# A decoder step on eight cores: another order for VectorE's sums and residuals at the two places where the blocks of the feed-forward network meet their output projection

**Profiler page.** How to read it: one execution, slowest core, us unless ns; L and a number is a source line. 1 busy time by engine, 2 the same in 40 slices (tenths; PEclk the granted TensorE clock), 3 DMA queues, 4 the chain that set the end, 5 groups by cost and what they waited for, 6 DMA issues and landing times.

```text
span 1796.1 us, 36418 instructions; the slowest of 8 cores (1778.1 to 1796.1 us)
## 1 busy us (share of the span) xinstructions
PE 1711.8 (95%) x13500; PEld 1260.3 (70%) x13500; DVE 984.1 (55%) x2050; ACT 380.4 (21%) x777; POOL 127.5 (7%) x189
## 2 busy tenths in 40 slices
PE   3598999999999999999999999999999999999997
PEld 1355565466777777756678887887888778888764
DVE  0501733055655555434675656876666687666567
ACT  4334201321121221112531111001111100111122
POOL 0100101010000001000000000000000000000100
PEclk8689999999999999999999999999999999999999
DMA  9999897096677766793837773447544444745525
GB/s 259 158 163 145 141 155 141 1 163 117 105 131 130 126 118 118 131 221 107 142 64 135 133 168 71 76 81 156 86 80 83 84 71 72 169 75 92 85 57 200
DMA packets 55883, 216.09 MB, mean 120 GB/s; under 512 B 3808, under 2 KB 6368, under 8 KB 54048
## 3 DMA queue, kind: packets, MB, share of 16 engines
q0 software_dynamic: 45824, 174.07, 57.1%
q1 hardware_dynamic: 9456, 39.30, 6.5%
q10 hardware_dynamic: 432, 0.38, 0.1%
HBM read 374.63 MB, written 13.18 MB: 216 GB/s over the span
## 4 chain that ended last, share of the span: by engine, by line
PE 88%; DMA 9%; DVE 1%; issue 1%; ACT 0%; POOL 0%; DVEq 0%; SPq 0%; ACTq 0%; POOLq 0%
PE PS L674 50%; PE PS L405 16%; PE PS L814 7%; PE PS L745 7%; DMA ring<-w_ada 3%; PE PS L627 3%; PE PS L520 2%; DMA ring<-w_out 2%; DMA ring<-w_in 2%; DMA R<-h_kept 1%; DMA R<-xT 1%; PE PS L453 1%; PE PS L424 1%; PE PS L440 0%; DVE R L1863 0%
## 5 line engine op out<-in xcount | busy, mean ns | idle before, releaser
L674 PE MATMUL PS<-R,ring 128*128 128x272 bf16 x4124 | 495.8, 279 | 3.7 <-DMA R<-h_kept 3.5
L674 PEld LDWEIGHTS PS<-R,ring 128*128 128x128 bf16 x4124 | 402.2, 98 | 80.3 <-issue 6.2
L674 PE MATMUL PS<-R,X 128*128 128x272 bf16 x2988 | 362.8, 279 | 0.0
L674 PEld LDWEIGHTS PS<-R,X 128*128 128x128 bf16 x2988 | 291.5, 98 | 56.1 <-issue 0.6
L405 PE MATMUL PS<-R,ring 128*128 128x363 bf16 (+2 forms) x1504 | 237.6, 319 | 4.0 <-DMA ring<-w_out 2.5
L405 PEld LDWEIGHTS PS<-R,ring 128*128 128x128 bf16 x1504 | 146.9, 98 | 90.5 <-issue 6.7
L1525 DVE TENSOR_TENSOR X<-ring 128x1024 bf16<-128x1024 bf16 x213 | 136.5, 684 | 42.2 <-DMA ring<-w_in 35.6
L1062 ACT COPY R<-PS 128x272 f32<-128x272 f32 x142 | 54.7, 385 | 489.0 <-PE PS L674 481.4
L745 PE MATMUL PS<-R,ring 128*128 128x363 bf16 (+1 forms) x768 | 121.0, 318 | 0.7 <-ACT MISC L1076 0.7
L1547 DVE TENSOR_TENSOR R<-PS,R 128x272 f32<-128x272 f32 x142 | 62.3, 441 | 95.6 <-ACT R L1062 94.9
L1567 DVE TENSOR_TENSOR PS<-R,PS 128x272 f32<-128x272 f32 x142 | 63.3, 446 | 91.6 <-ACT R L1191 60.7
(11 more groups left out here) (259 smaller groups left out, 1820.6 us busy)
## 6 DMA issues: line engine op xcount, KB each, us to landing
ring<-w_ada POOLq DMA_DIRECT2D x44, 1024.0 KB, 12.3
ring<-w_fi POOLq DMA_DIRECT2D x44, 1024.0 KB, 10.3
ring<-w_in POOLq DMA_DIRECT2D x31, 1024.0 KB, 13.8
ring<-w_fo POOLq DMA_DIRECT2D x16, 1024.0 KB, 8.4
R<-xT SPq DMA_DIRECT2D x4, 2180.0 KB, 21.0
R<-xT SPq DMA_DIRECT2D x8, 1088.0 KB, 20.5
ring<-w_pab POOLq DMA_DIRECT2D x16, 512.0 KB, 11.4
R<-h_kept SPq DMA_DIRECT2D x6, 1088.0 KB, 8.5
```

Of the source, the lines that this page charges most:

```text
L674: ins = pe.matmul(PS[:, b, 0:QT], lhsT=left[:, k, :], rhs=right[k][:, QT * s:QT * s + QT], start=first and k == 0, stop=k == 7, skip_group ...
```

**Old kernel.**

- median of 3 runs: 1800.95 us
- the three runs: 1799.62, 1800.95, 1945.02 us
- the profiled execution's own time: 1797.64 us
- its span, slowest core (core 0): 1796.1 us
- spans of the eight cores: 1778.1 to 1796.1 us
- granted TensorE clock, mean of core 0: 0.978
- TensorE, share of the span busy: 95%
- VectorE, share of the span busy: 55%

**Computes.**

```python
h2 = _rms(x, g_ffn) * (1 + sc_f) + sh_f
gate, up = jnp.split(h2 @ w_ffn_in, 2, axis=-1)      # D_MODEL 2048, D_FF 5632
x = x + gt_f * ((jax.nn.silu(gate) * up) @ w_ffn_out)
return x                                             # then a last RMS norm
```

**Change tried.** In `first_pair` the two first sums of the weights and the sums of the activations move ahead of the residuals, and `act_21_11` comes to its end (it stood in `act_products` of mp = 1, ahead of `quarters_22`). `act_12_22` gets a wait of its own for unit (t, m) = (1, 1), since it no longer stands behind the residuals that implied it. In `act_products` the panel mp = 1 gets an order of its own: `sums_34` ahead of `w_late`, and the three sums of the next panel's weights each one step later. The other panels keep theirs. On POOL the panel 17 (33) loses its wait for p2 of the projection's last panel, and the next one, 18 (34), waits until h21+h22 has landed.

```diff
     def act_12_22(b):
 
+        dve.wait_ge(*K.full.after(("fo", b, 1, 1)))
         dve.wait_ge(*K.dved.after(("h11+12", ("fo", b))))
...
         act_sums(b, j1, "h11+22", "p1", K.h11_22, 0, HT, K.act_late)
-        for m in (0, 1):
-            residual(("fo", b), 80, m, 0)
         w_early(first, (0, 1))
         act_sums(b, j1, "h11+12", "p5", K.h11_12, 0, 0)
         for m in (0, 1):
+            residual(("fo", b), 80, m, 0)
+        act_sums(b, j1, "h21+22", "p2", K.h21_22, HT, HT)
+        w_early(first, (2,))
+        for m in (0, 1):
             residual(("fo", b), 80, m, 1)
-        w_early(first, (2,))
-        act_sums(b, j1, "h21+22", "p2", K.h21_22, HT, HT)
+        act_12_22(b)
         for m in (0, 1):
             residual(("fo", b), 80, m, 2)
-        act_12_22(b)
+        act_21_11(b)
 
     def act_products(b, mp, another):
 
         j = ("fo", b, mp)
-        w_late(j)
-        sums_34(j)
-        w_early(another, (0,))
-        sums_134(j)
-        w_early(another, (1,))
-        quarters_11(j, lambda s: ("fo", b, 2 * mp + 1, 0, s))
-        w_early(another, (2,))
         if mp == 1:
-            act_21_11(b)
-        quarters_22(j)
+            sums_34(j)
+            w_late(j)
+            sums_134(j)
+            quarters_11(j, lambda s: ("fo", b, 2 * mp + 1, 0, s))
+            w_early(another, (0,))
+            quarters_22(j)
+            w_early(another, (1,))
+        else:
+            w_late(j)
+            sums_34(j)
+            w_early(another, (0,))
+            sums_134(j)
+            w_early(another, (1,))
+            quarters_11(j, lambda s: ("fo", b, 2 * mp + 1, 0, s))
+            w_early(another, (2,))
+            quarters_22(j)
         for i, half in ((0, 1), (0, 0), (1, 1)):
+            if mp == 1 and i == 1:
+                w_early(another, (2,))
             for s in (0, 1):
                 residual_quarter(j, i, half, s)
...
             for b in range(LAST):
-                if (what, no) == ("w_fi", FFN_BLOCKS[b][1] + 1):
-                    pool.wait_ge(*K.full.after(("p2", ("fo", b, 7), 1)))
+                if (what, no) == ("w_fi", FFN_BLOCKS[b][1] + 2):
+                    pool.wait_ge(*K.kept["h21+22"].after(b + 1))
```

**After the run.** The kernel needs nearly the same time, 0.48% less.

| | before | after |
|---|---|---|
| median of 5 runs | 1801.58 us | 1791.76 us |
| ratio of the runs, with its 95% interval | | 0.9952 (0.994 to 0.9963) |
| the profiled execution's own time | 1797.64 us | 1790.23 us |
| its span, slowest core | 1796.1 us (core 0) | 1788.7 us (core 7) |
| TensorE's waits for VectorE and h_kept at the seams, by start distances | 7.4 us (core 0) | 0 us (core 7) |

Runs in which the cores of one die were slowed, like one of 1945.02 us of the kernel before, are left out of every ratio in this document. A wait "by start distance" is the time from one matmul's start to the next one's, less what it is where nothing is waited for.

A forecast was written before the change was run, and what follows sets the result against it. TensorE bounds the kernel, 88% of the last chain, so only its standing still can be bought back. Stalls of 3.65 + 3.77 = 7.42 us, taken off the 1800.95 us median, gave 1793.5 us, range 1790 to 1798.5.

The forecast's parts named there:

- the sum: Core 0's seam stalls: 3.65 + 3.77 = 7.42 us less, span 1788.7 us, profiled execution 1790.2 us.
- Part A: VectorE's new order at mp = 1 removes TensorE's wait for `quarters_22` at both seams: 1.82 + 1.83 = 3.65 us.
- The room of 1.0 to 1.5 us: VectorE's slack at mp = 1: 1.5 us before p6 is due, 1 us before the next panel's p4.
- The forecast's room of 1.5 us: At mp = 1, slack of `quarters_22`'s first half before p6 is due at 1134.01; it was 1.82 us late.
- Part B: New DMA waits remove the stalls for h_kept at panels 16 and 32: 2.62 + 1.15 = 3.77 us.
- The landing of panel 17: At the first seam, issued at 1201.5, panel 17 lands 8.1 us later, at 1209.6, nearly clear of h_kept.
- The price of an overlap: DMA queues share engines packet by packet; each us panel 17 overlaps h_kept costs it about half a us.
- the first rival: Panel 17 lands late over h_kept, so only part A's gain is left: 1797.3 us, chance 0.12.
- Panel 17 isn't out of the way: Landing over 2 us later than its 8.1, it eats h_kept's 1.0 us of room; 1797.3 us, chance 0.12.
- The wait takes another place: In mp = 1, p7 or the next p4 waits instead, leaving only part B: 1797.2 us, chance 0.06.
- VectorE's chain becomes the longer one: At mp = 1, products hang behind `act_21_11`; 4.7 us late per seam loses all 7.4 us; chance 0.03.
- It doesn't do what it says: Panel 17's slot frees only with mp = 7, issue at 1214.4; about part A's time; "nothing at all" had 0.02.

The follow-up runs named there:

- e3: Kernel before plus GpSimd's new waits; of VectorE's new order only mp = 1's three sums of the next panel's weights moved, behind `quarters_22`; ratio 0.9954 to before.
- e10: Changed kernel with panel 17 (33) held until p3 of the projection's last panel; ratio 0.9987 to the kernel before.
- e5: Changed kernel without GpSimd's wait for h21+h22 ahead of panel 18 (34); ratio 0.9974 to the kernel before.
- e2: Kernel before with GpSimd's new waits alone, VectorE's order as before; ratio 0.9964 to the kernel before.
- e4: The changed kernel itself, both parts, run beside the single-part kernels on one chip; ratio 0.9943 to the kernel before.
- e8: Changed kernel with six useless VectorE additions per seam behind `act_21_11`; ratio 0.9983 to the kernel before.
- e6: Changed kernel with the wait for h21+h22 ahead of panel 17 (33) in place of 18 (34); ratio 1.0031 to the kernel before.
- e9: Changed kernel with `first_pair` in before's order, residuals ahead of the sums, `act_21_11` still at its end; ratio 0.9957 to the kernel before.

**Why the prediction was right, and where its steps were off.**

**What bounds the kernel, and the sum.** The method held for the size: four panels at the seams laid beside an undisturbed one, 7.42 us, and the slowest core's span went from 1796.1 to 1788.7, since all four now take 12.98 us. The measured 8.6 us (6.7 to 10.8) and 10.3 (7.4 to 13.1) hold the 7.4, at their lower end. That the profiled execution came out within 0.1 us of the sum is luck. Its slowest core is another one than before, and the five runs of the changed kernel lie between 1790.23 and 1793.76.

**Part A** was right in size and in its working: 3.65 us forecast, 4.3 (2.5 to 5.9) measured alone, no wait left on any core. The starts worked out for `sums_34` and `quarters_22` were within 0.12 us of the trace. The room of 1.0 to 1.5 us was confirmed by the six additions (1.4 us). The step "`quarters_22` may start as late as p6 is due" was used in the same way in e3's expectation and is wrong by 0.59 us, the time from the start of the subtraction to the matmul that waits for it. The forecast's room of 1.5 us hid that.

**Part B** gave what was forecast or more, 6.5 us (4.0 to 8.8) alone against 3.77, and three of its steps were off.

- *The core.* The term was taken from core 0 alone. The time is that of whichever core ends last, and a core that waits longer for h_kept is more likely to be it; a sum over the longer cores of before gives 3.8 to 5.9 us. The likely reason for the surplus is this; the intervals don't separate it from none.
- *The landing of panel 17.* It was to take the 8.1 us of panel 16. Over the cores and seams of the changed kernel's execution it took 8.5 to 10.7 us, on core 7 this:

```profile
R<-h_kept SPq DMA_DIRECT2D x3, 1088.0 KB, 9.1
ring<-w_fi POOLq DMA_DIRECT2D x1, 1024.0 KB, 10.5
```

  From 1206 to 1210 us, when the forecast already had h_kept flowing (from 1209.2), only the weights' queue moved anything there:

```profile
q0 software_dynamic: 154, 0.63, 99.2%
```

- *The price of an overlap.* "Each us that panel 17 overlaps h_kept costs it about half a us" is true of a us of overlap in which both flow, but the overlap is stretched as well, since panel 17 runs at half rate too. Nor is it the same "whichever was issued first": behind a panel 17 in flight h_kept began late (last section). h_kept ends last, so its end is moved by the full time of the bytes ahead of it and beside it: 4.0 us for 3.7 us on core 6 of e10, 3.8 us in the mean of the longer cores (2.4 on the others), and in e5 a wait twice as long as forecast. Once both flowed the packets did alternate as the Trainium skill has it ("DMA: Bandwidth & Descriptors", "Queues, rings and completion order"), and the earlier trace rows agree with it, 139 packets beside 136; my use of that rule was at fault, not the rule. With the right price the first rival, part A alone, deserved more than 0.12: panel 17 late by little over 1 us would have begun it.

What covered these errors is another term: with nothing beside it h_kept runs faster than it did in the earlier trace rows. Core 7 after, from 1212 to 1218 us, 2.43 MB where it had been 1.95:

```profile
q1 hardware_dynamic: 311, 2.43, 99.3%
```

so that it lands when the forecast had it (1220.0 against 1220.1), though it began later. That the two errors cancel is luck.

**The rivals.** *Panel 17 isn't out of the way* had its condition met: on core 7 the landing was 2.4 us later than the 8.1. Yet no wait came in that execution, as h_kept ran faster. It came true in part elsewhere: in e2 with up to 2.0 us, and in e4 with 0.3 to 0.5 us on three cores (1, 6 and 7). *The wait takes another place* didn't come. *VectorE's chain becomes the longer one* is real as a mechanism (e8) and far off. *It doesn't do what it says* fell with the first issue at 1201.45. Panel 18's hold cost nothing: TensorE never waited for it.

**What to carry to other kernels.**

When the bounding engine does the same work many times, subtract an undisturbed period from the disturbed one; it gives the size of each stall without trusting the printed idle time, and an order of work on the second engine can then be checked due time by due time. Do it on every core that could be the last one, not on the last one of a single execution. When a fetch with a due time shares the DMA engines, count the bytes issued ahead of and beside it as one queue: here each us by which the other load came later moved the fetch's end by about a us on the cores that set the time. So either the load is out of the way before, or it is held until the fetch has landed, if its own due time allows it. Holding panel 17 by 3.7 us (0.9987) or until the landing (1.0031) was no better here than holding nothing (0.9974).

**What the runs showed of the hardware that wasn't expected.**

A fetch of SyncE's queue that is issued while a load of GpSimd's queue is in flight begins late. On core 6 of e10 panel 17 was issued at 1203.96 and h_kept at 1205.34. From 1205 to 1210 us only the weights' queue (q0) moved packets, and from 1210 to 1216 us the two alternated:

```profile
q0 software_dynamic: 133, 0.54, 72.4%
...
q1 hardware_dynamic: 136, 1.13, 53.5%
q0 software_dynamic: 134, 0.50, 46.7%
```

With nothing in flight (core 3 of e6, first issue at 1204.42) h_kept's queue had moved this by 1207:

```profile
q1 hardware_dynamic: 40, 0.35, 51.1%
```

In packets, the first one of h_kept came 3.5 to 5.1 us behind its issue in e10, and 0.9 to 1.0 us in e6, over all cores and both seams. What holds it back no run shows.

The rate at which h_kept flows by itself isn't one number. It was 2.43 MB in 6 us in the changed kernel (above) and 1.97 MB in 6 us on core 0 of e2 at its second seam, with nothing of its own core beside it (1521 to 1527 us):

```profile
q1 hardware_dynamic: 255, 1.97, 98.1%
```

That core and its neighbour, core 1, issued their first fetches 4.2 us apart there by their own spans' time (1516.6 and 1520.8), where the pairs of the changed kernel's profile were 8.7 to 10.9 us apart; the two cores 5.5 us apart in e4 (6 and 7) were again slower than the others, and core 7 of them waited 0.35 us at each seam. In e9, too, pairs were as near as 5 us, and there were waits for h_kept on four cores. It looks as if the two cores of a pair slow each other when they are near to one another. The trace doesn't tie the two cores' clocks together, and no run moved one core against its neighbour, so this stays open.
